# Sums over blocks of the activations made on TensorE with identity products

### Which function is being tuned?

```python
# block one
ff = (jax.nn.silu(h2 @ w_ffn_gate[l]) * (h2 @ w_ffn_up[l])) @ w_ffn_down[l]
...
# block two
up = causal_dwconv(hn @ w_up[l], conv_w[l], conv_b[l])
g, u = jnp.split(up, 2, axis=-1)
ffn = (jax.nn.silu(g) * u) @ w_down[l]
```

### What was edited?

GpSimd makes no activation sums. VectorE makes the first 12 in block one and the first 8 in block two, in three shares between the ordinary tiles. The rest (`made_late`: 8 sums in block one, 12 in block two) are made by TensorE right behind its last ordinary tile: four matmuls for each sum, with an identity or a negated identity as the stationary operand, add the high and low parts of both blocks into one PSUM bank. ScalarE rounds the high part out of the bank, VectorE subtracts it from the bank for the low part, and a bank is used again once its low part is made (four banks in turn). GpSimd makes the two identities. The order of ScalarE's and VectorE's work around the last ordinary tile changes with this.

```diff
-        self.made_by_dve = [*range(8), *range(12, 16), 18, 19]
+        self.made_by_dve = [*range(8 if conv else 12)]
+        self.made_late = [*range(len(self.made_by_dve), 12), *range(16, 20), *range(12, 16)]
...
     def pool(self, pool, closing):
...
         pool.wait_ge(self.split_done, 10)
-        for m in range(4):
-            whole(m, 8 + m)
+        nc.gpsimd.tensor_scalar(self.units[:, 0], closing.cst["ident"], 1.0, 0.0, ALU.mult, ALU.add)
+        nc.gpsimd.tensor_scalar(self.units[:, 1], closing.cst["ident"], -1.0, 0.0, ALU.mult, ALU.add).then_inc(self.units_made, 1)
         lows(0, 0)
-        pool.wait_ge(self.old_left, 2)
-        for m in range(4, 6):
-            whole(m, 12 + m)
...
     def pe(self, pe, closing):
...
         pe.wait_ge(self.read, 5)
+        pe.wait_ge(self.units_made, 1)
+        for m, n in enumerate(self.made_late):
+            if m >= 4:
+                pe.wait_ge(self.late_lo, m - 3)
+            a, b, op, dest = self.summed(n)
+            plus, signed = self.units[:, 0], self.units[:, 0 if op == ALU.add else 1]
+            bank = core.ps[:, m % 4, :]
+            nc.tensor.matmul(bank, plus, a.hi, start=True, stop=False)
+            nc.tensor.matmul(bank, plus, a.lo, start=False, stop=False)
+            nc.tensor.matmul(bank, signed, b.hi, start=False, stop=False)
+            nc.tensor.matmul(bank, signed, b.lo, start=False, stop=True).then_inc(self.late_sum, 1)
...
+                    if p < 4:
+                        pe.wait_ge(self.late_lo, len(self.made_late) - 3 + p)
                     if p == 3:
                         pe.wait_ge(self.sum_lo, 8)
                     if p == 4:
-                        pe.wait_ge(self.pool_made, 4)
+                        pe.wait_ge(self.sum_lo, len(self.made_by_dve))
                         pe.wait_ge(self.read, 6)
-                    if p == 5:
-                        pe.wait_ge(self.pool_made, 6)
-                    if p == 6:
-                        pe.wait_ge(self.sum_lo, 12)
...
     def act(self, act):
+        def late():
+            for m, n in enumerate(self.made_late):
+                act.wait_ge(self.late_sum, m + 1)
+                nc.scalar.activation(self.summed(n)[3].hi, self.core.ps[:, m % 4, :], ACT.Copy).then_inc(self.late_hi, 1)
...
-        for p in range(7):
+        for p in range(3):
             self.high(act, 0, 0, p)
-        for n in self.made_by_dve[8:10]:
-            self.sum_high(act, n)
-        old(1, 1)
-        for n in self.made_by_dve[10:]:
-            self.sum_high(act, n)
+        if self.conv:
+            base(1, 1, 0)
+            late()
+            gate(1, 1)
+            base(1, 1, 1)
+        else:
+            old(1, 1)
+            late()
+        for p in range(3, 7):
+            self.high(act, 0, 0, p)
...
     def dve(self, dve):
+        def late():
+            for m, n in enumerate(self.made_late):
+                dest = self.summed(n)[3]
+                dve.wait_ge(self.late_hi, m + 1)
+                nc.vector.tensor_tensor(dest.lo, self.core.ps[:, m % 4, :], dest.hi.bitcast(F32), ALU.subtract).then_inc(self.late_lo, 1)
...
+        for p in range(3):
             self.pair(dve, nc.vector, 0, 0, p)
-        dve.wait_ge(self.pair_lo, 7 + 5)
-        dve.wait_ge(self.old_left, 1)
-        self.make_sums(dve, chain, 8, 10)
-        old(1, 1)
-        self.make_sums(dve, chain, 10, 12)
-        dve.wait_ge(self.old_left, 2)
-        dve.wait_ge(self.pool_made, 4)
-        self.make_sums(dve, chain, 12, 14)
-        dve.wait_ge(self.sum_lo, 14)
+        old(1, 1, late)
+        for p in range(3, self.by_dve):
+            self.pair(dve, nc.vector, 0, 0, p)
+        dve.wait_ge(self.late_lo, len(self.made_late))
```

More of the change, by code:

```diff
@@ L1342, in __init__ @@
         self.z = lay(base + 112, "conv_out", [P, 2, SEQ])
-        self.s1, self.pool_sum = lay(base + 120, "kept", [P, HALF]), lay(base + 112, "pool_sum", [P, HALF])
+        self.s1 = lay(base + 120, "kept", [P, HALF])
+        self.units = lay(base + 112, "units", [P, 2, P], R32)
         self.by_dve = 3 if conv else 5
-        self.made_by_dve = [*range(8), *range(12, 16), 18, 19]
+        self.made_by_dve = [*range(8 if conv else 12)]
+        self.made_late = [*range(len(self.made_by_dve), 12), *range(16, 20), *range(12, 16)]
         self.w_got = [core.sem("w_got0"), core.sem("w_got1")]
@@ L1349, in __init__ @@
                                                "split_done", "passed"))
-        (self.sum_made, self.sum_hi, self.sum_lo, self.old_left, self.pool_made, self.pool_own) = (core.sem(n) for n in (
-            "sum_made", "sum_hi", "sum_lo", "old_left", "pool_made", "pool_own"))
+        (self.sum_made, self.sum_hi, self.sum_lo, self.units_made, self.late_sum, self.late_hi, self.late_lo) = (core.sem(n) for n in (
+            "sum_made", "sum_hi", "sum_lo", "units_made", "late_sum", "late_hi", "late_lo"))
         (self.pair_sum, self.pair_hi, self.pair_lo, self.m_done, self.copied, self.part, self.gate_done, self.conv_base, self.conv_taps, self.pool_pair) = (
@@ L1461, in low, with pool @@
         self.nc.gpsimd.tensor_tensor(self.wp.lo[:, p], src, self.wp.hi[:, p].bitcast(F32), ALU.subtract).then_inc(self.pair_lo, 1)
-    def pool(self, pool):
+    def pool(self, pool, closing):
         nc = self.nc
+        pool.sem_inc(self.pair_lo, 7)
         for j in range(2):
@@ L1469, in pool @@
                 split_tile(nc, pool, self.passed, self.hi_done, 4 + 2 * j + s + 1, self.raw[:, s], self.w[:, s], self.split_done)
[L1470 to L1482, removed]
+        pool.wait_ge(self.split_done, 10)
+        nc.gpsimd.tensor_scalar(self.units[:, 0], closing.cst["ident"], 1.0, 0.0, ALU.mult, ALU.add)
+        nc.gpsimd.tensor_scalar(self.units[:, 1], closing.cst["ident"], -1.0, 0.0, ALU.mult, ALU.add).then_inc(self.units_made, 1)
         def lows(i, s):
@@ L1488, in lows @@
                     self.pair(pool, nc.gpsimd, i, s, p + 2)
-        pool.wait_ge(self.split_done, 10)
-        for m in range(4):
-            whole(m, 8 + m)
         lows(0, 0)
-        pool.wait_ge(self.old_left, 2)
-        for m in range(4, 6):
-            whole(m, 12 + m)
         def one(i, last):
@@ L1535, in pe @@
                 pe.wait_ge(self.split_done, 4 + 2 * j + s + 3)
[L1536 to L1542, removed]
+                for hf in range(2):
+                    for k in range(KD):
+                        last = multiply(nc, core.ps[:, 4 * j + 2 * s + hf, :], self.w[:, s, k], h.half(k, hf), k == 0, k == KD - 1)
                 last.then_inc(self.mm_done, 1)
         pe.wait_ge(self.read, 5)
+        pe.wait_ge(self.units_made, 1)
[9 more added lines that the diff above has]
+            nc.tensor.matmul(bank, signed, b.lo, start=False, stop=True).then_inc(self.late_sum, 1)
         def one(i, last):
@@ L1557, in one @@
                     if p == 4:
-                        pe.wait_ge(self.pool_made, 4)
+                        pe.wait_ge(self.sum_lo, len(self.made_by_dve))
                         pe.wait_ge(self.read, 6)
-                    if p == 5:
-                        pe.wait_ge(self.pool_made, 6)
-                    if p == 6:
-                        pe.wait_ge(self.sum_lo, 12)
                     for k in range(4):
-                        if p == 5 and k > 1:
-                            pe.wait_ge(self.sum_lo, 11 + k)
                         done = multiply(nc, core.ps[:, p, :], self.wp[:, p, k], self.moving(p, k), k == 0, k == 3)
@@ L1594, in act, with base, gate @@
         nc, y = self.nc, self.y
+        def base(i, j, s):
+            taps, bias = self.conv
+            at = lambda row: slice(i * 2 + (row * 2 * FT + s * FT + j), i * 2 + (row * 2 * FT + s * FT + j) + 1)
+            act.wait_ge(self.read, 2 * i + j + 1)
+            act.wait_ge(self.mm_done, i * 4 + (2 * j + s + 3))
+            if i and s:
+                act.wait_ge(self.spilled[j], 16 * i)
+            if i and not s:
+                act.wait_ge(self.act_done, 2 * (i - 1) + j + 1)
+            nc.scalar.activation(y[:, j, s], self.banks(j, s), ACT.Identity, scale=taps[:, at(2)], bias=bias[:, at(0)]).then_inc(self.base_done, 1)
+        def gate(i, j):
+            act.wait_ge(self.taps_done, i * 2 + (j + 1))
+            nc.scalar.activation(y[:, j, 0], y[:, j, 0], ACT.Silu).then_inc(self.silu_done, 1)
+        def late():
+            for m, n in enumerate(self.made_late):
+                act.wait_ge(self.late_sum, m + 1)
+                nc.scalar.activation(self.summed(n)[3].hi, self.core.ps[:, m % 4, :], ACT.Copy).then_inc(self.late_hi, 1)
         def old(i, j):
@@ L1598, in old @@
             if self.conv:
[L1599 to L1611, removed]
+                base(i, j, 0)
+                gate(i, j)
+                base(i, j, 1)
             else:
@@ L1618, in act @@
         act.sem_inc(self.copied, 3)
-        for n in range(3):
-            self.sum_high(act, n)
-        old(0, 0)
-        for n in range(3, 6):
```

(58 more changed lines are left out.)

### Where does the old version spend its time?

How to read it: one execution, slowest core, us unless ns; L and a number is a source line. 1 busy time by engine, 2 the same in 40 slices (tenths; PEclk the granted TensorE clock), 3 DMA queues, 4 the chain that set the end, 5 groups by cost and what they waited for, 6 DMA issues and landing times. The chain is left out here.

```text
span 3054.0 us, 38768 instructions
## 1 busy us (share of the span) xinstructions
PE 2789.0 (91%) x13616; PEld 2310.9 (76%) x13616; DVE 1797.2 (59%) x2712; ACT 1219.4 (40%) x2220; POOL 1243.6 (41%) x892
## 2 busy tenths in 40 slices
PE   2999999999996999999998889979999599997998
PEld 2878888787785888878887667768878488886877
DVE  6646646422574766621746988765467677775143
ACT  3115545200531433323644667445353244442243
POOL 2001123332636544534642143530163766663454
PEclk9999999999998999999999999989999799998999
DMA  4531111322421222245530123100232112223452
GB/s 183 190 121 28 29 35 56 97 69 93 149 78 46 83 82 82 76 148 164 179 111 8 35 66 102 41 8 1 84 131 68 57 62 80 78 83 135 159 182 90
DMA packets 175948, 272.34 MB, mean 89 GB/s; under 512 B 12984, under 2 KB 105272, under 8 KB 175800
## 3 DMA queue, kind: packets, MB, share of 16 engines
q1 hardware_dynamic: 175800, 270.39, 26.8%
HBM read 224.21 MB, written 46.14 MB: 89 GB/s over the span
## 5 line engine op out<-in xcount | busy, mean ns | idle before, releaser
L1938 POOL TENSOR_TENSOR sb_out_lo<-sb_out_raw,sb_out_hi 128x512 fp32r<-128x512 f32 (+1 forms) x176 | 313.7, 1789 | 482.7 <-ACT sb_out_hi L1925 482.6
L133 PE MATMUL psum<-sb_out_hi,sb_a_hi 128*128 128x512 f32 x928 | 366.6, 395 | 10.4 <-DVE sb_a_lo L1930 9.6
L135 PE MATMUL psum<-sb_out_hi,sb_a_lo 128*128 128x512 f32 x928 | 363.3, 391 | 0.0
L134 PE MATMUL psum<-sb_out_lo,sb_a_hi 128*128 128x512 f32 x928 | 363.2, 391 | 0.0
L1461 POOL TENSOR_TENSOR sb_pair_lo<-sb_pair_sum,sb_pair_hi 128x512 fp32r<-128x512 f32 x180 | 236.8, 1328 | 247.5 <-ACT sb_pair_hi L1591 247.5
L133 PE MATMUL psum<-sb_h_hi,sb_w_hi 128*128 128x512 f32 x640 | 259.9, 406 | 13.9 <-POOL sb_w_lo L928 8.7
L135 PE MATMUL psum<-sb_h_hi,sb_w_lo 128*128 128x512 f32 x640 | 252.3, 394 | 0.0
L134 PE MATMUL psum<-sb_h_lo,sb_w_hi 128*128 128x512 f32 x640 | 252.1, 394 | 0.0
L133 PE MATMUL psum<-sb_h_hi,sb_pair_hi 128*128 128x512 f32 x576 | 226.5, 393 | 10.6 <-DVE sb_h_lo L1696 10.6
L1591 ACT ACTIVATE sb_pair_hi<-sb_pair_sum 128x512 fp32r<-128x512 f32 x180 | 113.4, 630 | 285.4 <-DVE sb_pair_sum L1711 209.6
L134 PE MATMUL psum<-sb_h_lo,sb_pair_hi 128*128 128x512 f32 x576 | 225.6, 392 | 0.0
(11 more groups left out here) (467 smaller groups left out, 6583.0 us busy)
## 6 DMA issues: line engine op xcount, KB each, us to landing
act_kept<-sb_gate_up SPq DMA_DIRECT2D x40, 512.0 KB, 3.0
sb_pairs_raw<-in_w_up SPq DMA_DIRECT2D x18, 1024.0 KB, 5.3
sb_late_w<-in_w_ada SPq DMA_DIRECT2D x32, 512.0 KB, 4.9
sb_w_raw<-in_w_in SPq DMA_DIRECT2D x54, 256.0 KB, 3.0
sb_out_raw<-in_w_ffn_down SPq DMA_DIRECT2D x44, 256.0 KB, 3.2
sb_out_raw<-in_w_down SPq DMA_DIRECT2D x44, 256.0 KB, 2.8
sb_out_raw<-in_w_ffn_down SPq DMA_DIRECT2D x21, 512.0 KB, 3.7
sb_out_raw<-in_w_down SPq DMA_DIRECT2D x21, 512.0 KB, 3.6
```

The source lines that it names most:

```text
L133: nc.tensor.matmul(out, stationary.hi, moving.hi, start=start, stop=False)
L134: nc.tensor.matmul(out, stationary.hi, moving.lo, start=False, stop=False)
L135: return nc.tensor.matmul(out, stationary.lo, moving.hi, start=False, stop=stop)
L1938: self.nc.gpsimd.tensor_tensor(w.lo, raw, w.hi.bitcast(F32), ALU.subtract).then_inc(self.w_lo, 1)
```

### How fast was the old version?

| what | us |
|---|---|
| median of 3 runs (3051.83 to 3057.19) | 3052.15 |
| the profiled execution's time | 3055.76 |
| its span | 3054.0 |
| TensorE busy | 2789.0 (91%) |
| VectorE busy | 1797.2 (59%) |
| ScalarE busy | 1219.4 (40%) |
| GpSimd busy | 1243.6 (41%) |
| ScalarE's rounding of a 128x512 block, L1591, mean | 0.630 |
| VectorE's operation of a 128x512 block with one operand in PSUM, L1776, mean | 0.682 |

### What happened to the run time?

New time over old: 0.9826, so faster.

The changed kernel took 2999.16 us (median of four runs, 2996.22 to 3003.25) against 3051.99 us (3048.95 to 3057.19): a ratio of 0.9826, 95% interval 0.9807 to 0.9845, 52.8 us less. The spans of the two profiled executions, 3054.0 and 3001.5 us, differ by 52.5 us.

What follows compares the result with a forecast made beforehand. The prediction took TensorE, stopping three times in each block before the first seven products are through, as the bound: 54.2 (waits) + 12 (restarts) - 17.8 (added matmuls) - 2 (new waits) = 46.4 us off 3052.15, so 3006 us, range 2998 to 3021.

Steps and rivals of the forecast that it cites:

- All six waits go: TensorE's three waits before each block's first seven products: all removed, 23.4 us in block one, 30.8 in block two, 54.2 us.
- The added matmuls lie on the path, 17.8 us: Late sums on TensorE, 8 and 12 of four matmuls each: 80 at 0.222 us add 17.8 us.
- feared hand-over without overlap: Late sums: three engines take turns, matmuls at lower clock, some 4 us each, 80 us, ending near 3066 us; slower 0.03.
- Restarts at the lower clock, an estimate of 12 us: TensorE restarts at the lower clock after each stop: 2 us each, 12 us for six, counted as saved.
- 2 us of new waits: Allowance against the gain: block two's fifth sum held up about 1 us, plus small waits elsewhere, 2 us.
- VectorE's taps holding up block two's fifth sum: Block two: VectorE's taps stand ahead of the first low part and hold the fifth sum up about 1 us.
- 46.4 us forecast: Whole kernel: 54.2 + 12 - 17.8 - 2 = 46.4 us off 3052.15 us.

### Why was the prediction right, and by how much it missed?

The time was forecast at 3006 us, between 2998 and 3021, and came out at 2999.2 us: 1.2 us inside the lower end. The direction held, and so did the mechanism in the main: TensorE's stops went. Two terms of the sum were off, both to the low side: the restarts cost more than estimated, and the small waits shrank where they were expected to grow. And in block one the same gain came without TensorE's sums.

**The main cause.** TensorE stood still before the first seven products because block sums of the activations were made by engines that need several times as long: in the traces a sum took GpSimd 6.0 to 7.9 us, VectorE 3.0 us with GpSimd idle, and TensorE 0.91 us. With the change TensorE's three stops in each block, 23.4 us in block one and 30.8 us in block two, are all gone, and with them the slow matmuls behind each stop, for 18.1 us of added TensorE work. The stretch from the last ordinary product to the end of the nine rounds went from 372.9 to 350.0 us in block one and from 387.6 to 356.4 us in block two, 54.1 us together. Moving GpSimd's first four sums behind its parts of the first seven weight sums, with nothing else changed, won nothing (ratio 0.9996): the first wait went and the later ones grew by as much.

In the kernel before, the two engines also held each other up. These are VectorE's rows ahead of its read of the last ordinary tile in block one (start, duration, instruction; in brackets the idle time before it and what ended it):

```profile
956.00 2.27 DVE L1711 TENSOR_TENSOR sb_pair_sum<-sb_pairs_raw 128x512 f32<-128x512 f32 x2 [24.34 <-POOL sb_pair_lo L1461]
...
963.69 1.76 DVE L1688 TENSOR_TENSOR sb_pair_sum<-sb_h_hi 128x512 f32<-128x512 f32 x1 [2.13 <-POOL sb_pair_lo L1461]
965.49 1.67 DVE L1689 TENSOR_TENSOR sb_pair_sum<-sb_pair_sum,sb_h_lo 128x512 f32<-128x512 f32 x1
967.19 1.67 DVE L1690 TENSOR_TENSOR sb_pair_sum<-sb_pair_sum,sb_h_lo 128x512 f32<-128x512 f32 x1
...
976.48 1.21 DVE L1733 TENSOR_TENSOR sb_gate_up<-sb_gate_up,psum 128x1024 f32<-128x1024 f32 x1
```

VectorE stood idle for 24.3 us until GpSimd, behind its four sums, had made the first low part of a weight sum (sb_pair_lo). Then its two sums ahead of the tile took 12.8 us (963.69 to 976.48 us), 6.4 us each, while GpSimd was at work, mostly on its last two sums. Only then could VectorE read the banks that TensorE's 8.9 us wait was for. So in block one GpSimd's sums stand behind the second wait too, by way of VectorE's queue.

**"All six waits go": right, but TensorE is needed for it only in block two.** With the sums that TensorE makes in the change given to VectorE, behind its parts of the first seven weight sums, and none on GpSimd, the kernel took 3020.9 us. Block one lost nothing by it (350.2 against 350.0 us), since two of its eight sums were begun ahead of the last tile's work, the others mostly fitted beside the first products at 3.0 us each, and one wait of 5.0 us was left, which with its restart cost as much as the identity products. Block two, with twelve late sums behind VectorE's convolution taps, got 26.2 us of waits back. So the prediction's account, in which the sums leave the other engines' queues for TensorE, is needed in block two; in block one it was enough that they left GpSimd and that the order was new, and no run separates these two.

**"The added matmuls lie on the path, 17.8 us": right.** Making every one of TensorE's sums twice cost 18.0 us more. The feared hand-over without overlap, some 4 us a sum and 3066 us in all, did not come: the sums started 0.91 us apart at a granted clock of 1.00.

**"Restarts at the lower clock, an estimate of 12 us": too small.** What the two stretches of the kernel before had over TensorE's work was 30.1 and 44.8 us; without the waits (23.4 us; 30.8 us and 4.7 us of small ones) 6.7 and 9.3 us are left, 16.0 us for six stops. The estimate took 2 us for a stop; this remainder is 2.2 us a stop in block one and 3.1 us in block two. The slow matmuls alone, what their starts in the trace lie apart over 0.2267 us, make 6.1 and 7.6 us of it; the rest, some 0.2 us for each wait, lies at the edges of the stops and of block two's small waits. That idleness is the cause was shown by filling two of the three waits of each block with matmuls of no use: the granted clock behind them was 1.00, where it had been 0.77 to 0.86. The Trainium skill, "TensorE: Matmul & The Clock Gate", section "What's actually happening", says that the engine is throttled by default and that activity releases the throttle; the clock of 1.00 behind the filled waits agrees.

**"2 us of new waits": too large.** No wait came up at the late sums. The one that was forecast, VectorE's taps holding up block two's fifth sum, did not happen: the taps ended at 2366.42 us, 1.0 us before VectorE began the first low part, which it did 0.6 us after ScalarE had begun the high part.

**Not foreseen:** the small waits in block two's rounds (TensorE for ScalarE's copies and GpSimd's low parts) were 2.1 us instead of 4.7 us. They were 4.9 us with the sums on VectorE, 3.3 us with GpSimd's order alone changed, 6.1 us with matmuls of no use in the waits and 1.8 us with TensorE's sums made twice; they are low in both kernels whose sums TensorE makes, but no run tells why.

The terms as measured, stops, restarts and small waits less the added matmuls: 54.2 + 16.0 + 2.6 - 18.1 = 54.7 us, against 46.4 us forecast, 54.1 us in the two stretches and 52.5 us in the spans; the 1.6 us between the last two lie in other parts of the kernel.

### What carries over to other kernels?

Where TensorE waits for additions on other engines, four identity products at full rate can be the cheapest way to add and subtract blocks, even though they lie on TensorE's own path: here 0.91 us for a sum of four 128x512 blocks against 3.0 us on VectorE with GpSimd idle and 6.0 to 7.9 us on GpSimd, as long as ScalarE and VectorE empty the banks faster than TensorE fills them. Reordering GpSimd's queue did not help here, as its 40 us of sums still had to end before the sixth product could start; look at how much work must end before a product starts, not only at what stands first. When you count a stop of TensorE, add the slow matmuls behind it, 2 to 3 us a stop here. And try the cheaper half of a change by itself: in block one the new order with VectorE's sums took 350.2 us where TensorE's took 350.0.

### What did the hardware show that I had not expected?

An operation of VectorE with one operand in PSUM kept its time beside a working GpSimd, and one with both in SBUF did not. In the changed kernel GpSimd is idle up to 956.96 us and makes low parts from 959.47 to 962.92 us:

```profile
955.46 1.29 DVE L1716 TENSOR_TENSOR sb_pair_sum<-sb_pairs_raw 128x512 f32<-128x512 f32 x2 [0.21 <-DVE sb_gate_up L1750]
958.29 3.47 DVE L1716 TENSOR_TENSOR sb_pair_sum<-sb_pairs_raw 128x512 f32<-128x512 f32 x2 [1.53 <-POOL sb_pair_lo L1463]
961.68 0.67 DVE L1785 TENSOR_TENSOR sb_gate_up<-sb_kept,psum 128x512 f32<-128x512 f32 x1
```

```profile
959.47 3.45 POOL L1463 TENSOR_TENSOR sb_pair_lo<-sb_pairs_raw,sb_pair_hi 128x512 fp32r<-128x512 f32 x2
```

Two additions from SBUF took 3.47 us beside GpSimd, 1.7 us each, where the two with GpSimd idle had taken 1.29 us; the addition with a PSUM operand took 0.67 us beside the same low parts. The Trainium skill, "SBUF — State Buffer", section "Who interferes with whom", says that a VectorE instruction with two SBUF inputs contends with a GpSimd instruction that reads SBUF, and one with at most one, outside the two-port modes, does not; these rows agree. In the kernel before it cost time: two of VectorE's sums beside a working GpSimd took 6.4 us each, where a sum took 3.0 us with GpSimd idle. The subtraction behind TensorE's sums reads PSUM, so it should not suffer this; GpSimd was idle beside it, so that is not shown here.
